# First SwiGLU network of a decoder layer in two phases, its down product with seven terms

### What is the reference?

```python
def modulate(h, shift, scale):
    return h * (1 + scale[:, None, :]) + shift[:, None, :]

def swiglu(h, w_gate, w_up, w_down):
    return (jax.nn.silu(h @ w_gate) * (h @ w_up)) @ w_down

mod = c_act @ w_mod[l] + b_mod[l]                       # 9 vectors of 1024
sh1, sc1, g1, sh2, sc2, g2, sh3, sc3, g3 = jnp.split(mod, N_MOD, axis=-1)

h = modulate(rms_norm(x, norm_ffn1[l]), sh1, sc1)
x = x + FFN_RES_WEIGHT * g1 * swiglu(h, ffn1_gate[l], ffn1_up[l], ffn1_down[l])   # D_FF = 2816

h = modulate(rms_norm(x, norm_mix[l]), sh2, sc2)
x = x + g2 * token_mixing(h, ...)
h = modulate(rms_norm(x, norm_ffn2[l]), sh3, sc3)
x = x + FFN_RES_WEIGHT * g3 * swiglu(h, ffn2_gate[l], ffn2_up[l], ffn2_down[l])
return rms_norm(x, norm_final)
```

### What was edited?

The first network has two phases. In the first, all 11 steps compute gate and up; their product u of each step stays in a tile u_out. GpSimd makes four differences of its blocks and writes them with three of the blocks to DRAM. In the second phase the down product is made as a product of 2 x 2 blocks too: seven terms (A11, A12, S2, A22, S3, S1, S4), each of 11 parts, that sum in PSUM over all of the inner width, in four sets of 128 output features; only after a term is its result added to x (in one or two places). The weights of down are loaded by halves, their sums made by VectorE; u comes back from DRAM. Operands of both phases go through the same ring of six. The first gate's eight modulations move from the early rows to the late ones, which are then 56: eight at the end of the first norm, and six in each of eight steps. The sums of h are made by VectorE up to the sixth (before: the fourth), ahead of the first gate and up results; the sums of squares of the first norm are made by VectorE before TensorE totals them. The mixer's norm of the first half of the tokens stands within the down phase.

```diff
-EARLY_MODS = [2 * c + j for c in range(KC) for j in (1, 0)] + list(range(GATE_AT, REST_AT))
-LATE_MODS = list(range(REST_AT, MODC))
+EARLY_MODS = [2 * c + j for c in range(KC) for j in (1, 0)]
+LATE_MODS = list(range(GATE_AT, MODC))
+LATE_IN_PLAIN = 8
-DVE_SUMS = SUMS_AT[1] + 1
+DVE_SUMS = SUMS_AT[2] + 1
+SETS = D // P // 2
+TERMS = [A11, A12, S2, A22, S3, S1, S4]
+OPENS = (A11, A12, A22, S1)
+IN_FIRST_BANKS = (A11, S2, S3)
+N_DOWN = len(TERMS) * ITERS
+AHEAD = RING // 2
+ADDED_TO = {A11: [(0, 0)], A12: [(0, 0)], S2: [(0, 1)], A22: [(KH, 0)], S3: [(KH, 0), (KH, 1)],
+            S1: [(KH, 1)], S4: [(0, 1)]}
+WEIGHT_SUMS_AT = {S1: 11, S2: 13, S4: 25, S3: 36}
...
@@ sync: loads
             def load_late(m):
                 if m == 0:
-                    sp.wait_ge(u_lo_done, 4 * PLAIN)
+                    sp.wait_ge(n_lo, NORM_AT[1])
                 else:
                     sp.wait_ge(late_used, m)
                 sp.dma_start(late_raw[:], w_modT[len(EARLY_MODS) + m]).then_inc(late_landed, 16)
+            for n in (6, 7, 8):
+                load_weights(n)
+            load_lates(LATE_IN_PLAIN)
+            load_weights(9)
             for i in range(PLAIN, ITERS):
                 n = CPI * i
...
+                for m in range(n + 2, n + 6):
+                    if m < CPI * ITERS:
+                        load_weights(m)
+                    if m % 2 == 1:
+                        load_lates(3)
...
@@ gpsimd
+            def save_pair(i):
+                pool.wait_ge(uf_done, 4 * i + 4)
+                pool.wait_ge(u_saved, 32 * i)
+                b11, b12, b21, b22 = (u_out[:, U_PLACE[f, h], :] for f in range(FPI) for h in range(NH2))
+                t1, t2, t3, t4 = (t_out[:, n, :] for n in range(4))
+                for n, (to, a, c) in enumerate(((t1, b12, b11), (t2, b22, t1), (t3, b22, b12), (t4, b21, t2))):
+                    if n in (1, 3):
+                        pool.wait_ge(pair_ready, 4 * i + n)
+                    nc.gpsimd.tensor_tensor(to, a, c, ALU.subtract).then_inc(pair_ready, 1)
+                pool.wait_ge(pair_ready, 4 * i + 4)
+                pool.dma_start(u_dram.ap()[i, :, 0:U_KEPT, :], u_out[:, 0:U_KEPT, :]).then_inc(u_saved, 16)
+                pool.dma_start(u_dram.ap()[i, :, U_KEPT:N_U, :], t_out[:]).then_inc(u_saved, 16)
...
@@ tensor
-            def gate_up(i, f):
+            def gate_up(f):
                 places = [(j, h) for j in range(2) for h in range(NH2)]
                 for j, h in places if f == 0 else sorted(places, key=lambda place: place[1]):
-                    n = i * CPI + 2 * f + j
-                    pe.wait_ge(lo_split, order(n) + 1)
+                    n = CPI + 2 * f + j
+                    unit = 2 * f + h
+                    pe.wait_ge(lo_split, n + 1)
                     if j == 0:
-                        n_before = i * 4 + 2 * f + h - 1
-                        pe.wait_ge(uf_done, max(n_before, 4))
-                    if i == 1 and f == 0:
-                        pe.wait_ge(x_added, KC + 1 + 2 * h + j)
+                        pe.wait_ge(uf_done, unit + 1)
                     for k in range(KC):
-                        mm = row_product(2 * h, n, j, h, k)
+                        mm = row_product(2 * unit, n, j, h, k)
...
+            def down_part(n):
+                t, f = divmod(n, ITERS)
+                term = TERMS[t]
+                w, u = op_slot(down_op(n, 0)), op_slot(down_op(n, 1))
+                pe.wait_ge(lo_split, gate_up_order(down_op(n, 1)) + 1)
+                if f == 0 and term in (A11, A12):
+                    pe.wait_ge(combined, 8 * (ITERS - PLAIN) - (4 if term == A11 else 0))
+                for s in range(SETS):
+                    if f == 0 and term not in (A11, A12):
+                        before = {S2: A11, A22: A12, S3: S2, S1: A22, S4: S1}[term]
+                        pe.wait_ge(x_added, ADDED_BEFORE[before] + s + 1)
+                    mm = product(ps[:, term_bank(term, s), :], op_hi[:, w, blk(s)], op_lo[:, w, blk(s)],
+                                 op_hi[:, u, :], op_lo[:, u, :], term in OPENS and f == 0, f == ITERS - 1,
+                                 skip_group_check=True)
+                    if s == SETS - 1:
+                        mm.then_inc(pair_done, 1)
+                    elif f == ITERS - 1:
+                        mm.then_inc(set_done, 1)
+
+            def first_ffn():
+                first_columns()
+                for f in range(FPI):
+                    gate_up(f)
+                for i in range(PLAIN, ITERS):
+                    for j in range(2):
+                        seven_products(i, j)
+                for n in range(N_DOWN):
+                    if n == TOTAL_AT:
+                        pe.wait_ge(x_added, ADDED_BEFORE[S1])
+                        total(0)
+                    if n == SPREAD_AT:
+                        spread(STD_AT[1])
+                    down_part(n)
...
@@ vector
             def first_norm():
                 everything = slice(0, T)
+                first_squares_sum()
                 early_modulation(0)
+                invert(0)
                 early_modulation(1)
+                invert(1)
                 column_modulation(0)
...
-                early_modulation(2 * KC)
                 first_lo(KC - 1, everything, KC + 1)
                 lo_part(4)
                 lo_part(5)
-                early_modulation(2 * KC + 1)
+                first_sums()
+                for _ in range(LATE_IN_PLAIN):
+                    late_modulation()
+                split_sums(0)
...
             def first_step():
-                gates = iter(range(2 * KC + 2, 3 * KC))
                 for h in range(NH2):
-                    multiply(0, 0, h, first_unit(h, 0))
-                    early_modulation(next(gates))
-                    multiply(0, 1, h, first_unit(h, 1))
...
-                for n in range(16):
-                    added(0, n)
+                    for f in range(FPI):
+                        multiply(0, f, h, first_unit(h, f))
+                    if h == 0:
+                        continue
+                    lo_part(6)
+                    lo_part(7)
...
+            def down_phase():
+                for n in range(AHEAD, N_DOWN):
+                    t, late = divmod(n - AHEAD + 1, ITERS)
+                    if t >= 1 and late == 0 and TERMS[t - 1] == S1:
+                        for s in range(SETS):
+                            added(S1, 0, s)
+                    op_lo_part(down_op(n, 0))
+                    op_lo_part(down_op(n, 1))
+                    sum_of_weights(n)
+                    if t >= 1 and late < len(ADDED_TO[TERMS[t - 1]]) and TERMS[t - 1] != S1:
+                        for s in range(SETS):
+                            added(TERMS[t - 1], late, s)
...
```

More of the change, by code:

```diff
@@ L333, in build @@
         t3_split = sem("t3_split")
-        mod_landed = [sem(f"mod_landed{j}") for j in range(EARLY_SLOTS)]
+        mod_or_u_landed = [sem(f"mod_or_u_landed{j}") for j in range(EARLY_SLOTS)]
         column_ready = sem("column_ready")
@@ L517, in op_source, with op_free @@
                 m, s_sums[:, sum_slot(m), :])
[L519 to L534, removed]
+        def op_free(o):
+            if o >= GATE_UP_OPERANDS + RING:
+                return pair_done, (o - GATE_UP_OPERANDS) // 2 - AHEAD + 1
+            if o >= RING:
+                return prod_done, o - RING + 1
+            return gu_ready, 4 if o < RING - FIRST_RING else 8
         def split_slot(n):
-            return n % SPLIT if n < W_OWN else 2 + (n - W_OWN) % OWN_SLOTS
+            return n - W_KV if n < W_OWN else 2 + (n - W_OWN) % OWN_SLOTS
         def r_bank(n):
@@ L619, in _ @@
                     load_weights(n)
-            for n in range(CPI + 1, CPI * PLAIN + RAW):
-                load_weights(n)
-            late = iter(range(1, len(LATE_MODS)))
+            late = iter(range(len(LATE_MODS)))
             def load_lates(count):
@@ L643, in _ @@
-            for n in range(CPI * ITERS + RAW, N_FIRST):
-                if n == W_OWN + OWN_SLOTS:
-                    load_mixer_inputs()
-                if n == W_OWN + OWN_SLOTS + 2:
+                for m in range(n + 2, n + 6):
[3 more added lines that the diff above has]
+                        load_lates(3)
+            sp.wait_ge(lo_split, raw_used(CPI * ITERS - RAW))
+            load_u(0)
+            load_u(1)
@@ new lines, in _ @@
+            for f in range(EARLY_TILES, ITERS):
+                load_down(A11, f)
+            sp.wait_ge(prod_done, GATE_UP_OPERANDS)
+            halves = iter([(what, f) for f in range(ITERS) for what in DOWN_HALVES])
+            for n in range(U_RING, N_DOWN):
+                load_u(n)
+                for _, (what, f) in zip(range(2), halves):
+                    load_down(what, f)
+                if n == 2 * ITERS + 2:
+                    load_mixer_inputs()
+                    for j in range(4):
+                        load_proj(j)
```

(111 more changed lines are left out.)

745 lines of the change are left out of this document (365 added, 380 removed).

### What does the profiler show before the change?

One profiled execution on the slowest core, in us unless ns is written; L12 is line 12 of the kernel. 1 busy time (PEld: TensorE's weight loads), 2 busy tenths in 40 slices (PEclk: granted clock), 3 DMA queues, 4 the chain that ended last, 5 costly groups with the idle time before them and its releaser, 6 DMA issues.

```text
span 950.3 us, 10826 instructions; the slowest of 8 cores (944.0 to 950.3 us)
## 1 busy us (share of the span) xinstructions
PE 912.0 (96%) x4046; PEld 737.0 (78%) x4046; DVE 683.3 (72%) x950; ACT 372.9 (39%) x589; POOL 154.9 (16%) x114
## 2 busy tenths in 40 slices
PE   7889999999999999999999999999999989989995
PEld 5768788777887888888888888888887775668884
DVE  0399973777678776786776877768658777369986
ACT  4233221442241432414324233242345455378774
POOL 0000027321212211122112221122205300000000
PEclk9999999999999999999999999999999999989999
DMA  8397621034241342413414134151123519339992
GB/s 257 100 292 217 121 88 52 16 110 133 89 148 53 111 133 87 155 48 111 133 67 164 58 111 133 50 172 45 44 89 111 177 51 311 124 119 314 338 320 107
DMA packets 34169, 127.33 MB, mean 134 GB/s; under 512 B 4114, under 2 KB 4290, under 8 KB 33604
## 3 DMA queue, kind: packets, MB, share of 16 engines
q1 hardware_dynamic: 33524, 123.48, 39.7%
q0 software_dynamic: 592, 3.16, 1.6%
HBM read 126.09 MB, written 2.11 MB: 135 GB/s over the span
## 4 chain that ended last, share of the span: by engine, by line
PE 77%; DVE 11%; DMA 6%; issue 2%; ACT 2%; POOL 2%; SPq 0%; DVEq 0%; ACTq 0%; POOLq 0%
PE ps L755 20%; PE ps L757 20%; PE ps L756 20%; PE ps L1198 5%; DMA w_raw<-wstream_in 4%; PE ps L762 3%; PE ps L1215 2%; DMA late_raw<-w_modT_in 2%; POOL acc L681 2%; DVE op_lo L1807 1%; PE ps L1135 1%; DVE w_lo L2212 1%; PE ps L1064 1%; DVE res L1980 1%; PE ps L1067 1%
## 5 line engine op out<-in xcount | busy, mean ns | idle before, releaser
L1937 DVE SCALAR_TENSOR_TENSOR x<-ps,gate_v,x 128x512 f32<-128x512 f32 x176 | 129.4, 748 | 45.9 <-PE ps L757 45.3
L1314 ACT ACTIVATE op_hi<-s_sums 128x512 fp32r<-128x512 f32 x72 | 44.5, 628 | 202.7 <-PE ps L757 104.3
L755 PE MATMUL ps<-h_lo,op_hi 128*128 128x512 f32 x288 | 112.5, 391 | 2.5 <-DVE res L1980 1.6
L755 PE MATMUL ps<-u_lo,op_hi 128*128 128x512 f32 x288 | 113.2, 393 | 0.3 <-DVE u_lo L1992 0.3
L756 PE MATMUL ps<-u_hi,op_lo 128*128 128x512 f32 x288 | 112.8, 392 | 0.0
L757 PE MATMUL ps<-u_hi,op_hi 128*128 128x512 f32 x288 | 112.8, 392 | 0.0
L756 PE MATMUL ps<-h_hi,op_lo 128*128 128x512 f32 x288 | 112.1, 389 | 0.0
L757 PE MATMUL ps<-h_hi,op_hi 128*128 128x512 f32 x288 | 112.1, 389 | 0.0
L1807 DVE TENSOR_TENSOR op_lo<-w_raw,op_hi 128x512 fp32r<-128x512 f32 x90 | 75.9, 845 | 27.0 <-ACT op_hi L1314 26.0
L1807 DVE TENSOR_TENSOR op_lo<-s_sums,op_hi 128x512 fp32r<-128x512 f32 x72 | 58.1, 817 | 40.7 <-ACT op_hi L1314 40.6
L755 PE MATMUL ps<-t_lo,op_hi 128*128 128x512 f32 x216 | 84.2, 390 | 1.5 <-DVE op_lo L1807 1.2
(11 more groups left out here) (260 smaller groups left out, 1804.4 us busy)
## 6 DMA issues: line engine op xcount, KB each, us to landing
w_raw<-wstream_in SPq DMA_DIRECT2D x91, 512.0 KB, 5.0
raw_h<-wstream_in SPq DMA_DIRECT2D x51, 512.0 KB, 12.9
late_raw<-w_modT_in SPq DMA_DIRECT2D x48, 512.0 KB, 3.5
mod_raw<-w_modT_in SPq DMA_DIRECT2D x24, 512.0 KB, 6.0
x<-xT_in SPq DMA_DIRECT2D x8, 512.0 KB, 10.1
wo_hi<-wo_in SPq DMA_DIRECT2D x1, 3072.0 KB, 13.7
line_dram<-one_line_dram POOLq DMA_DIRECT2D x1, 1536.0 KB, 15.2
w_uq<-uq_in SPq DMA_DIRECT2D x1, 1024.0 KB, 6.0
```

Source lines behind the costliest of these rows:

```text
L755: pe.matmul(psum, wh, al, start=start, stop=False, **group)
L1314: act.activation(op_hi[:, m % RING, :], op_source(i, m), ACT.Copy).then_inc(hi_split, 1)
L1937: dve.scalar_tensor_tensor(out=x[:, d, half(h)], in0=ps[:, y_bank(i, n), :], scalar=gate_v[:, 0, d:d + 1], in1=x[:, d, half(h)], op0=ALU.m ...
```

### How long did it take before?

| | |
|---|---|
| median of 3 runs | 953.31 us (952.93 to 968.06) |
| span of the profiled execution, slowest core (1) | 950.3 us |
| spans of all cores in it | 944.0 to 950.3 us |
| granted TensorE clock, mean of core 1 | 0.993 |
| TensorE (PE) busy | 912.0 us, 96% |
| VectorE (DVE) busy | 683.3 us, 72% |
| ScalarE (ACT) busy | 372.9 us, 39% |
| GpSimd (POOL) busy | 154.9 us, 16% |

### What did the forecast say?

The prediction took TensorE as the limit and summed 953 - 30 (matmuls) - 4 (norm) + 3 (new waits) + 47 (wait before the second step) + 2 (clock) = 971 us, range 950 to 986 us.

### Faster or slower?

New time over old: 1.0375, so slower.

The changed kernel is slower: 995.62 us in the median of four runs (987.28 to 1004.33), against 953.51 us. The ratio is 1.0375, with a 95% interval of 1.0354 to 1.0396.

A forecast was written before the change was run, and what follows sets the result against it.

The forecast's parts named there:

- the overlap: GpSimd's subtractions, weight sums, additions into x and the mixer's norm mostly fit beside TensorE's 2.7 us per down-product part.
- 3 us of new waits: Allowance for GpSimd's and VectorE's new work beside TensorE's 2.7 us per down-product part: 3 us added.
- 4 us from the mixer's norm: Gain of 4 us because the norm of the first half is now finished behind the down product.
- the wait ahead of the second step: TensorE stands about 47 us, all PSUM banks full, until VectorE's first gate and up multiply near 141 us.
- the first late modulation: Before the first gate and up multiply, after 24 sums of h: 1.2 us, followed by seven more totalling 32.2 us.
- TensorE's end of the first step: TensorE finishes the first gate and up step near 93.5 us, then stands for about 47 us.
- 29.8 us of matmuls removed: Down product goes from 352 to 308 products, 132 matmuls fewer at 0.2256 us: 29.8 us, all on the path.
- the clock: Allowance of 2 us for a lower clock behind TensorE's wait before the second step.
- no new waits in the nine gate and up steps: No term for these steps; only 3 us of new waits allowed, beside the down product's 2.7 us parts.

### Why was the prediction wrong?

The prediction gave 971 us with a range of 950 to 986 us; 987.28 and 989.75 us were measured. The changed kernel is slower because TensorE stood for 50.1 us before the second step and lost 29.2 us more from the third step to the end of the down product than before; 29.8 us of matmuls less and an earlier start by 12.6 us don't make up for it. The prediction had the direction and the first of these causes right. The step that failed is the overlap: it let GpSimd's and VectorE's new work fit beside TensorE, with 3 us of new waits in all, and gave the nine gate and up steps no term. In those steps the work forms a loop of 42.9 us, longer than the 37.9 us that TensorE needs for a step. Two smaller terms were also wrong: an earlier start was missed, and 4 us from the mixer's norm did not come.

**Right: the wait ahead of the second step.** It foresaw that VectorE would do 24 sums and eight late modulations before the first multiply, and that TensorE would stand for about 47 us because all eight PSUM banks hold results. The wait is 50.1 us. With only the eight late modulations moved behind the multiplies it was 13.2 us, and the kernel took 959.8 us, 28.7 us less. Each modulation after the first costs 4.61 us, 1.23 us of work and 3.2 to 3.6 us of waiting, because there is one buffer and the next load is issued only when the last row has been used. That the size came so near is in part luck, as two small misses work against each other. The prediction gave the first late modulation no wait, and it had 3.38 us. And it put TensorE's end of the first step near 93.5 us, where the kernel before shows its last matmul end near 95.3 us, which makes the wait 1.8 us shorter:

```profile
94.90 0.39 PE L757 MATMUL ps<-h_hi,extra_hi 128*128 128x512 f32 x1
```

The Trainium skill, "DMA: Bandwidth & Descriptors", section "Anatomy of one DMA — SWDGE (gpsimd) path", has about 2.0 us of fixed cost per transfer and the bytes at 436 GB/s beside it, an estimate of 3.2 us for 512 KB. These loads are issued in another way (by SyncE), but the median of 3.3 us that the late loads take to landing in this stretch agrees.

**Right: 29.8 us of matmuls removed.** The down product of 924 matmuls takes 213.0 us, 4.5 us above its 208.5 us at the distance of 0.2256 us; 3 us of waits had been allowed there.

**Right behind the wait, missed in the steps: the clock.** 2 us were allowed. Behind the wait, in which TensorE did nothing, the granted clock is 0.50, the lower level of 1.2 GHz, from 132 to 136 us, 0.92 from 136 to 140 us, and 1.00 from 140 to 178 us; from its first matmul at 132.8 us the second step takes 45.4 us for 192 matmuls that need 43.3 us at full clock, 2.1 us more. By the Trainium skill, "TensorE: Matmul & The Clock Gate", section "What's actually happening", the throttled state is the default and activity releases it, and the trace agrees. The prediction had no clock term for the nine steps, where it cost some 7.5 us.

**Wrong: no new waits in the nine gate and up steps.** The prediction held that GpSimd's differences and VectorE's new work mostly fit beside TensorE, judging single instructions by the 2.7 us of a part of the down product, and gave the nine steps nothing. Busy times do fit: in the 379 us of these steps VectorE is busy for 235.7, GpSimd for 170.3 and ScalarE for 135.8 us. But the work is a loop: GpSimd's differences of the last step, its weight sums behind them, ScalarE's high part, VectorE, whose reductions wait for the single late buffer in four places, then the weight load that waits for VectorE, and GpSimd again. One turn takes 42.9 us (first differences at 224.51 and 439.01 us, five steps). The nine steps take 379.0 us in place of 341.1, 26.9 us of it in waits and some 7.5 us in a lower clock. In the kernel before, a step had 59.6 us of matmuls (264 of them) for the same six late loads and four more operands; cutting the down product out of each step left 37.9 us and added four differences. That the loop had room before is read from its small losses, not tested. With the late loads of these steps left out the nine steps took 351.1 us and the kernel 961.31 us; with the differences left out and all loads there, 351.4 and 963.97 us; with everything there and the six modulations of a step only placed at even distances, 356.0 us and 967.33 to 969.07 us. So neither loads nor differences alone set the step; they stand one behind the other in one loop. From the first of the nine steps to the end of the down product the changed kernel loses 42.4 us to waits and clock. In the kernel before, the nine steps with their own down products lost 13.2 us (549.2 us for 2376 matmuls, which need 536.0 us): 29.2 us more are lost now.

**Missed: a first product that begins 12.6 us earlier.** The prediction gave nothing to the sums of squares on VectorE. In the kernel before TensorE summed them with 128 matmuls of one column, which took 27.46 us and ended at 38.5 us, while the last tile of x had been squared by 26 us. After, 16 such matmuls end at 28.2 us. The kernel before, core 1:

```profile
11.07 27.46 PE L762 MATMUL ps<-consts,first_squares 128*128 128x1 f32 x128 [0.71 <-DVE line L2301]
```

With this part alone undone, the first product began at 48.3 us in place of 35.2 us, and undisturbed cores took 994.3 to 1001.8 us, where those of the changed kernel took 976.6 to 988.0 us.

**Wrong: 4 us from the mixer's norm.** From the last matmuls of the down product to the end it is 218.1 us before and 217.8 us after, so finishing the norm of the first half earlier gained nothing there. Why not was not tested.

**The sum, as measured** (spans of 950.3 and 988.0 us, 37.7 us apart): 29.8 us of matmuls less, 12.6 us earlier start, 50.1 us of wait, 2.1 us of clock behind it, 29.2 us more lost in the steps and the down product, and the remaining 1.3 us less in other waits ahead of the steps and at the end. The missed earlier start hid 12.6 us of the 26 us that the steps and the down product lost beyond the 3 us allowed, so by luck the 971 us came nearer than the account behind it. The wait and the slow steps are separate costs: moving the eight modulations gave 28.7 us, leaving out the loads of the steps 27.2 us; with both, four undisturbed cores took 932.6 us in the median, against 984.7 us in the changed kernel and 947.1 us in the kernel before.

What stays open is how much of the loop would be left with a second late buffer, which was not tried.

### What carries over to other kernels?

When work is taken out of the bottleneck engine's loop, everything that ran in its shadow has to fit in the shorter one, and as a chain, not as busy time: add up one turn through engines, buffers and loads (here 43 us, no matmul in it) and compare it with the new step (37.9 us). Work that nobody waits for yet, with a load through a single buffer, does not belong ahead of the instruction that frees the bottleneck's banks; placed one to three at a time behind it, the same eight reductions cost TensorE 37 us less there and the kernel 28.7 us less. Spreading such loads over the step can be a free gain: here 20 us for one changed tuple. The sum of an engine's waits does not show it, as VectorE waited 9.4 us more for these loads in the nine steps (47.2 us in place of 37.8) while the kernel became faster; look at the waits that lie on the loop.

### What did the runs show of the hardware that was not expected?

A matmul of one column on float32 tiles cost nearly as much as one of 512 columns on the products' float32r tiles. The kernel before and the run in which TensorE again sums the squares itself show 128 of them in 27.46 us, 0.2145 us each, against 0.2256 us for the products. How much of it is the type was not tested.

VectorE can be held for the whole of a sequence on GpSimd. In the run that only moved the eight late modulations behind the first multiplies, core 6, one reduction took 15.36 us in place of 1.23 us. First VectorE's row, then GpSimd's of the same time:

```profile
107.48 15.36 DVE L1873 CUSTOM_DVE_ANT_0 late_raw<-late_raw,c_act 128x1024 f32<-128x1024 f32 x1 [3.29 <-DMA late_raw<-w_modT_in]
```

```profile
106.75 5.05 POOL L833 TENSOR_TENSOR t_sums<-h_hi,t_sums 128x512 f32<-128x512 f32 x4
111.75 5.01 POOL L833 TENSOR_TENSOR res<-res,h_lo 128x512 f32<-128x512 f32 x4
116.73 5.02 POOL L833 TENSOR_TENSOR t_sums<-t_sums,h_lo 128x512 f32<-128x512 f32 x4
```

GpSimd's twelve sums leave no gap and end at 121.75 us; the reduction, which reads two operands from SBUF, ends about a microsecond later. The same was seen on every core of that run (14.9 to 15.5 us). In the changed kernel itself four subtractions of VectorE, each with two operands from SBUF, took 10.30 us, where four of the same kind had taken 2.49 us at 129.59 us, with GpSimd idle; GpSimd's twelve sums ran from 143.02 to 158.05 us here:

```profile
152.47 10.30 DVE L1933 TENSOR_TENSOR t_lo<-t_sums,t_hi 128x512 fp32r<-128x512 f32 x4
```

The Trainium skill, "GPSIMD Engine Reference", section "1. Specifications", says that the two engines share SBUF interfaces and contend where VectorE has two SBUF inputs, and these rows agree. The held reduction probably explains why the run with the moved modulations lost 7.2 us again in the first of the nine steps, since the later loads wait for it, but that was not tested by itself.
